# Two steps of a banded attention stage change places: transposing one pair's probabilities, and one pair's row maxima against a group of selection rounds

## What was changed

Pairs are numbered from 0. The transposes of pair 1 (`probs(1)`) move ahead of the scores of pair 3 and of the values of pair 0. The third group of selection rounds (`topk`, first=8) moves behind the scores of pair 3. The modulation tile keeps its place between the transposes of pair 0 and what follows on TensorE. No instruction is added, removed or resized.

```diff
     scores(2, [], left, late=None)
     probs(0)
     scale(1)
+    ada_tiles(1)
+    probs(1)
+    scores(3, [], right, late=None)
     add("topk", first=8)
-    ada_tiles(1)
-    scores(3, [], right, late=None)
     values(0, (low,))
-    probs(1)
     scale(2)
     add("rope", what=[(1280, 8, None, HD)], rows=rows(), after=evicted(bq))
     bq_rows = count["rows"]
```

## The program it belongs to

```python
def swa_sink_attention(q, k, v, sinks):      # banded heads
    ...
    s = jnp.where(mask[None, :, None, None], s, -jnp.inf)
    sink = jnp.broadcast_to(sinks..., s.shape[:-1] + (1,))
    p = jax.nn.softmax(jnp.concatenate([s, sink], axis=-1), axis=-1)[..., :-1]
    o = jnp.einsum('bnkgqs,bnskd->bnqkgd', p.astype(vb.dtype), vb)

def dsa_attention(q, k, v, iq, ik, iw):      # sparse heads
    ...
        score = jnp.where(causal[None], score, -jnp.inf)
        _, idx = lax.top_k(score, n_top)     # n_top = 64
        ...
        s = jnp.where(valid[:, None], s, -jnp.inf)
        p = jax.nn.softmax(s, axis=-1)

def mixer_ab(h, cos, sin, w_in, q_norm, w_uq, w_uiq, sinks, w_out):
    ...
    return jnp.concatenate([ya, yb], axis=-1) @ w_out

def ada_modulation(c, w, b):                 # its weights stream in beside the mixers
    m = jax.nn.silu(c) @ w + b
```

## Where the time went without the edit

| | before |
| --- | --- |
| time, median of 3 runs | 1010.87 us (1009.94 to 1012.32) |
| the profiled execution: its own time, its span | 1012.22 us, 1010.4 us |
| busy: PE, DVE, ACT | 953.0, 704.8, 545.1 us |
| chain that ended last: PE, DVE, DMA, ACT | 69%, 12%, 9%, 6% |
| stage 92 to 97 us: PE, DVE, ACT busy of 5.00 us | 3.09, 4.72, 4.35 us |
| stage 97 to 102 us: PE, DVE, ACT busy of 5.00 us | 1.43, 4.76, 4.49 us |
| stage 102 to 107 us: PE, DVE, ACT busy of 5.00 us | 5.00, 4.61, 4.09 us |

### One profiled run, no edit

The page is one execution under the profiler, slowest core; times in us unless marked ns, Lnnn a source line. Parts: engine busy times, 40 slices in busy tenths (PEclk is TensorE's granted clock), DMA queues, the critical chain, the costliest instruction groups (busy, mean ns, idle before and its releaser), DMA issues.

```text
span 1010.4 us, 14631 instructions
## 1 busy us (share of the span) xinstructions
PE 953.0 (94%) x5660; PEld 776.8 (77%) x5660; DVE 704.8 (70%) x1053; ACT 545.1 (54%) x873; POOL 56.8 (6%) x51
## 2 busy tenths in 40 slices
PE   6986898999999999999899999999999999998995
PEld 3663577999898877777798989877888887875684
DVE  3588658867878886667874644588646778797775
ACT  3366645644455354654565545436565665657672
POOL 0001002300000001000431100000000000000000
PEclk9999999999999999999999999999999999999998
DMA  9848676899889589523889965546433355551151
GB/s 349 273 145 310 209 250 213 275 324 326 327 306 318 185 295 293 181 84 88 267 274 258 304 178 199 181 153 202 132 126 125 115 168 197 177 167 63 32 167 42
DMA packets 108212, 209.09 MB, mean 207 GB/s; under 512 B 3728, under 2 KB 37920, under 8 KB 108144
## 3 DMA queue, kind: packets, MB, share of 16 engines
q1 hardware_dynamic: 103808, 193.26, 56.4%
q0 software_dynamic: 4336, 14.90, 6.0%
HBM read 206.96 MB, written 1.18 MB: 206 GB/s over the span
## 4 chain that ended last, share of the span: by engine, by line
PE 69%; DVE 12%; DMA 9%; ACT 6%; issue 3%; SPq 1%; ACTq 0%; DVEq 0%
PE bank L1729 14%; PE bank L1732 14%; PE bank L1735 14%; DMA raw<-in_mlp_w 5%; PE bank L1796 4%; PE bank L1790 4%; PE bank L1793 4%; DVE w_lo L1922 3%; DMA raw<-in_ada_w 3%; ACT w_hi L1344 2%; PE bank L1811 2%; PE bank L1840 2%; PE bank L1639 1%; DMA tok<-in_ada_w 1%; PE bank L1885 1%
## 5 line engine op out<-in xcount | busy, mean ns | idle before, releaser
L1922 DVE TENSOR_TENSOR w_lo<-raw,w_hi 128x2048 fp32r<-128x2048 f32 (+2 forms) x134 | 308.2, 2308 | 154.6 <-ACT w_hi L1344 153.7
L1344 ACT ACTIVATE w_hi<-raw 128x2048 fp32r<-128x2048 f32 (+2 forms) x134 | 248.5, 1858 | 131.7 <-PE bank L1735 64.9
L1729 PE MATMUL bank<-w_hi,ht_hi 128*128 128x512 f32 (+1 forms) x528 | 146.2, 399 | 2.7 <-ACT full L1408 1.9
L1732 PE MATMUL bank<-w_lo,ht_hi 128*128 128x512 f32 (+1 forms) x544 | 145.9, 390 | 0.9 <-DVE w_lo L1922 0.9
L1735 PE MATMUL bank<-w_hi,ht_lo 128*128 128x512 f32 (+1 forms) x528 | 140.1, 387 | 0.0
L1732 PEld LDWEIGHTS bank<-w_lo,ht_hi 128*128 128x128 f32 x544 | 102.2, 190 | 23.6 <-DVE w_lo L1922 1.8
L1729 PEld LDWEIGHTS bank<-w_hi,ht_hi 128*128 128x128 f32 x528 | 94.9, 189 | 26.3 <-issue 7.7
L1735 PEld LDWEIGHTS bank<-w_hi,ht_lo 128*128 128x128 f32 x528 | 98.9, 189 | 20.8
L1732 PE MATMUL bank<-w_lo,hid_hi 128*128 128x512 f32 x256 | 68.5, 389 | 0.0
L1729 PE MATMUL bank<-w_hi,hid_hi 128*128 128x512 f32 x240 | 64.8, 392 | 0.0
L1735 PE MATMUL bank<-w_hi,hid_lo 128*128 128x512 f32 x240 | 64.2, 389 | 0.0
(11 more groups left out here) (252 smaller groups left out, 1246.0 us busy)
## 6 DMA issues: line engine op xcount, KB each, us to landing
raw<-in_mlp_w SPq DMA_DIRECT2D x64, 1024.0 KB, 6.3
raw<-in_ada_w SPq DMA_DIRECT2D x44, 1024.0 KB, 7.2
raw<-in_a_w_in SPq DMA_DIRECT2D x16, 1024.0 KB, 5.3
raw<-in_c_w_in SPq DMA_DIRECT2D x12, 1024.0 KB, 6.7
raw<-in_b_w_in SPq DMA_DIRECT2D x10, 1024.0 KB, 5.1
raw<-in_ple_w_gate SPq DMA_DIRECT2D x8, 1024.0 KB, 5.1
raw<-in_ab_w_in SPq DMA_DIRECT2D x4, 1024.0 KB, 9.9
tok<-in_ada_w SPq DMA_DIRECT2D x4, 1024.0 KB, 12.8
```

Source lines behind the costliest of these rows:

```text
L1344: nc.scalar.activation(split_parts(n)[0], raw_tile(t), ACT.Copy).then_inc(high_done, 1)
L1729: nc.tensor.matmul(dst, a_hi[:, first + k, rows], hi[:, k, :], start=it["first"] and k == 0, stop=False)
L1732: nc.tensor.matmul(dst, a_hi[:, first + k, rows], lo[:, k, :], start=False, stop=False)
L1922: nc.vector.tensor_tensor(lo, raw_tile(split[n]), hi.bitcast(F32), ALU.subtract).then_inc(low_done, 1)
```

## Expected

The prediction took VectorE to set the pace in this stretch. Its 6.0 us of idle time, less 1.9 us of slack and 0.2 us given back at the load, made 3.9 us more: 1014.8 us, range 1012.8 to 1016.8 us.

## Measured

The kernel now needs 0.58% more time.

The changed kernel took 1.0058 times the time of the kernel before (95% interval 1.0046 to 1.0071): on 1010.87 us that is 5.9 us more (4.6 to 7.2), or 1016.7 us. The median of 13 runs was 1017.14 us; the profiled execution took 1017.38 us, with a span of 1015.6 us against 1010.4 before. Slower was right and the size was too small: 3.9 us were forecast. The 1016.7 us lie at the upper end of the forecast range (1012.8 to 1016.8 us).

A forecast was written before the change was run, and what follows sets the result against it.

The forecast's parts named there:

- hole: VectorE, after the reciprocal of pair 1: idle 6.0 us, from 91.9 to about 97.9, until pair 3's scores are there.
- slack: Query transposes on TensorE: 1.9 us of slack against the rotation's end, so they start about 4.1 us later.
- given back: Load of 8.31 us behind the modulation product: perhaps 0.2 us back, since it may meet less other traffic.
- The way to the other side: Pair 1's copy and values run sooner, load's wait absorbs VectorE's hole: 1010.0 us; faster 0.03, within 0.2% 0.07.

## Looking back

### Why the prediction was right on the direction and too small

**The main cause, and it was named rightly.** VectorE set the pace of this stretch, and the change made it stand idle for 7.09 us: it now wants the fourth pair's maxima first, while TensorE makes their scores only behind transposes that wait for probabilities ScalarE is still dividing. It takes both moves. With the selection rounds put back ahead of the maxima (3.9 us of work that needs nothing from TensorE) the hole was 3.21 us and the kernel took 2.2 us more than before (1.1 to 3.3). That rest is the price of TensorE's new order: there the query transposes waited no longer for VectorE but stood behind the second pair's values, 3.2 us later than before. With TensorE's order put back and only the maxima kept early the hole was 1.30 us and the kernel took the same as before (ratio 1.0004, 0.9991 to 1.0018). Both at once cost 5.9 us (4.6 to 7.2).

**The sum, term by term.** The prediction was 6.0 us of hole, less 1.9 us of slack that the query transposes had behind the rotation, less 0.2 us given back at a weight load: 3.9 us. (Its own terms put the scores at 97.8 us, where it says about 97.9.) The trace after lies 0.74 us later already ahead of the change, which is taken off here. The two traces, each of one execution, then give, up to the first products of the sparse heads' value step, which began at 120.02 us before and 126.17 after, 5.4 us later (their whole spans, 1010.4 and 1015.6 us, differ by 5.2):

- hole: 7.1 us, not 6.0. The transposes took 1.51 instead of 1.02 us and the scores with their mask about 2.3 instead of 1.4, with TensorE at half clock (0.50 granted) behind its wait of 3.36 us. From the end of ScalarE's division to the maxima it was 3.1 us, where 2.0 were forecast; with TensorE's waits filled with unused products, at full clock, it was 2.2.
- slack: 1.6 us, close to the 1.9. The rotation ended 7.0 us later and the query transposes began 5.4 us later.
- half clock after that: 2.2 us, a term that the prediction did not have. From the start of the query transposes to the end of the modulation product it was 3.09 us before (103.38 to 106.47) and 5.29 us after.
- given back: 2.2 us, not 0.2. Before, TensorE stood 2.18 us for a load of weights; after, it does not wait there.

The lines of the kernel before on which the last three rest, the query transposes, the modulation product and the product that waits for the load:

```profile
103.38 1.30 PE L1708 MATMUL bank<-consts,tok 128*128 128x128 f32 x8
...
105.41 1.06 PE L1639 MATMUL bank<-raw,cs 128*32 128x512 f32 x8
...
114.89 1.07 PE L1639 MATMUL bank<-raw,cs 128*32 128x512 f32 x8 [2.18 <-DMA raw<-in_ada_w]
```

7.1 - 1.6 + 2.2 - 2.2 = 5.5 us, beside 5.4 read directly. So the step that failed is the size of two terms: the lengths of TensorE's work were taken from rows at full clock although the change itself put a wait ahead of them, and the load was taken as nearly fixed although its wait went away whole. That the time still came within the forecast range is in part luck: the 2.2 us of half clock that the sum left out and the 2.0 us more that the load gave back nearly cancel, and most of what remains is the 1.1 us of the hole.

**What the clock is worth is shown for the changed kernel, but not for the difference.** Unused products in TensorE's waits made the changed kernel 3.5 us faster, to 2.3 us above the kernel before (1.3 to 3.4), with the hole down to 6.14 us and the stretch behind the rotation to 2.86 us; no product waits for the load of weights in either of these two traces. The same remedy in the kernel before, whose granted clock was 0.52 from 101 to 104 us, made that 1.8 us faster (0.3 to 3.2), but there the load's wait went as well, so that the clock's share of it is not shown. Filled against filled the change costs 4.1 us (2.3 to 6.0), and the two filled traces, in which the load holds TensorE up for 0.3 us at most, differ by 5.8 us at the first products of the sparse heads' value step. That the change costs time with TensorE's waits filled too is shown; whether the low clock adds to it stays open, since the intervals are wider than the 1.8 us in question.

**The way to the other side did not come.** It was that the earlier transposes let the second pair's copy and values run sooner and the load's wait takes up the hole. The transposes hardly came earlier (96.06 us, or 95.32 with the 0.74 us taken off, against 95.44), since they waited for the same divided probabilities. The second pair's values began at 104.65 us instead of 100.57, because their bank waits for the copy of the first pair's values. On ScalarE that copy stands behind the fourth pair's exponentials, and these behind the copy of the second pair's transposed probabilities, which waited 4.39 us for the first pair's value products; the new order puts these behind the transposes on TensorE. The fourth pair's late maxima were taken by then: VectorE was done with them at 101.1 us, and the exponentials began at 102.23. The load's wait did vanish, for 2.2 us.

**The load's wait was argued, not tried.** Before, the load was issued at 106.53 us, just behind a transfer of GpSimd issued at 105.92 us; after, the same two were issued at about 114.9 and at 104.57 us, and the four loads of the stretch landed in 4.9 to 7.2 us instead of 7.1 to 9.2. In the four other kernels that were run GpSimd's transfer was issued 1.8 to 5.6 us ahead of the load, or 0.3 us behind it, and no product waited for the load (a weight load of TensorE for 0.8 us at most). That the other transfer made it slow fits, but no run took it away by itself.

### What to carry to other kernels

Before moving an item that waits ahead of one that does not, on the engine that sets the pace, ask when the awaited data will be there in the new order, not in the old: here one half of the change cost 2.2 us, the other nothing that could be told, and the two together 5.9. A list that orders all engines at once moves the producer and the consumer together, and independent work such as the selection rounds is worth most exactly in the place where its engine would else wait. Where a change makes TensorE wait, price what follows the wait at the rows that stand behind a wait, and look whether the kernel before pays this already: a fill of idle products, which did away with a wait for a load as well, was worth 1.8 us there.

### What the runs showed of the hardware

The granted clock fell to 0.50 of full speed, the lower of the two levels (1.2 of 2.4 GHz), behind TensorE's wait of 3.36 us in the changed kernel, and to a mean of 0.52 from 101 to 104 us behind its wait of 4.11 us in the kernel before. The same eight query transposes took 1.94 us at 0.50 in the changed kernel against 1.04 us at 1.00 in the filled kernel before. A low stretch also came behind shorter waits: in the filled changed kernel the clock was 0.62 from 92 to 95 us behind waits of 1.32 and 1.30 us, while the kernel before, with waits of 1.33 and 1.30 us in the same place, kept 1.00. Of the two levels the Trainium skill tells on the page "TensorE: Matmul & The Clock Gate", Part 1: a gate passes half of the pulses to an array that was idle and all to a busy one. The trace agrees, with 0.50 and 1.00.

Not expected was that unused products paid off in a kernel that looked full: with 3.72 us of them in the wait, the lines behind it went back to 0.87, 1.02 and 1.04 us, and the whole kernel became 1.8 us faster (0.3 to 3.2), the wait for a load that went with it included.
